# Three of four parts of an MLP's second product done by Strassen's seven products

### Which function is being tuned?

```python
m = rms_norm(h, mlp_norm[i])
h = h + jnp.square(jax.nn.relu(m @ w_mlp_up[i])) @ w_mlp_down[i]
...
return (of.reshape(B, L, D).astype(z.dtype) * jax.nn.silu(z)) @ w_out
```

### Which lines change?

- The second product's first and last groups stay as they were in size. The six groups between them become three super-groups of eight inner tiles. Each is a 2x2 by 2x2 block product done in Winograd's form, with seven products in place of eight: 21 steps, each of four token tiles by a chain of 12 matmuls. All eight banks are used.
- For 12 of the 14 Strassen blocks of the first product, VectorE makes four sums (S1 to S4) of the squared blocks, and seven tiles go to DRAM in place of four.
- Three of the four squared rectifications of such a block, which were one or two operations of VectorE behind the sums, become two operations of ScalarE each (rectify, then square).
- In the second product, the right operands are loaded in blocks of 1 MB into space that the first product leaves. VectorE makes four sums (T1 to T4) of them, and their low parts too; GpSimd makes those of the left operands.
- A term that three quarters of the result share is gathered in `term` and added by twelve operations at the end.
- In the last projection, the sums of squares are put between pieces of two output tiles.

```diff
+    PAIRS = range(2, 14)
+    SUMMED = (("A22", 0, 0), ("A11", 1, 1), ("A12", 5, 3), ("S1", 6, 0), ("S2", 7, 1), ("S3", 8, 2), ("S4", 9, 3))
...
+    ORDER = (("A11", "B11"), ("S1", "T1"), ("A12", "B21"), ("S4", "B22"), ("S3", "T3"), ("S2", "T2"), ("A22", "T4"))
+    GROUPS, PAIRS, PRODUCTS = 3, 4, 7
+    STEPS = GROUPS * PRODUCTS
...
+            def square_inner(b, i):
+                if i == 1:
+                    rectify(b, 1, unit_bank(b, 0)[:])
+                else:
+                    act.wait_ge(post_done, up.post(b, 2 if i == 0 else 3) + 1)
+                    act.wait_ge(inner_stored[i], 16 * up.stored_before(b, i))
+                    nc.scalar.activation(squares[i], unsquared[i // 2], ACT.Relu).then_inc(rectified, 1)
+                act.wait_ge(rectified, 4 * WHOLE + up.BY_ACT * (b - WHOLE) + i + 1)
+                nc.scalar.activation(squares[i], squares[i], ACT.Square).then_inc(act_squared, 1)
...
+            def inner_sums(b):
+                a22, a11, a21, a12 = squares
+                s1, s2, s4 = first_sum[b % 2], second_sum, unsquared[1]
+                dve.wait_ge(act_squared, up.BY_ACT * (b - WHOLE + 1))
+                for step, out, x, y, op in ((6, s1, a21, a22, ALU.add), (7, s2, s1, a11, ALU.subtract),
+                                            (8, a21, a11, a21, ALU.subtract), (9, s4, a12, s2, ALU.subtract)):
+                    dve.wait_ge(post_done, up.post(b, 7 if step == 8 else step))
+                    nc.vector.tensor_tensor(out, x, y, op).then_inc(post_done, 1)
...
+            for step in range(STEPS):
+                what = down.right(step)
+                for t in range(PAIRS):
...
+                    elif what in ("B11", "T2"):
+                        add_to(term[t], n, bank)
+                    else:
+                        row, half = {"B21": (t, 0), "T1": (t + 4, 1), "B22": (t, 1), "T3": (t + 4, 1), "T4": (t + 4, 0)}[what]
+                        add_to(c.H[:, row, cols_of(half)], n, bank)
+                    if step + 2 < STEPS:
+                        right_low(step + 2, t)
+                    if step + 3 in down.summed:
+                        right_sum(step + 3, t)
+                if step == STEPS - 2:
+                    correct()
...
+            for step in range(STEPS):
+                what = down.right(step)
+                fresh = what in ("B11", "T1", "T3", "T2")
+                pe.wait_ge(up_lo_ready, OPERANDS + RAW + PAIRS * (step + 1))
+                pe.wait_ge(right_lo_ready, RIGHT_AT + PAIRS * (step + 1))
+                for t in range(PAIRS):
+                    n = down.PLAIN + PAIRS * step + t
+                    pe.wait_ge(down_added, n - 7)
...
+                    chain(step_bank[n % 8][:], terms, fresh, True, down_ready)
...
             result(0, 0)
-            result(0, 1)
-            for n in range(DH, N):
-                hn.add_square(pe, n)
+            for h in range(DH):
+                result(0, 1 + h // 4, range(2 * (h % 4), 2 * (h % 4) + 2))
+                hn.add_square(pe, DH + h)
             hn.add_epsilon(pe, 1)
-            result(0, 2)
+            result(0, 3, range(0, 5))
             hn.wide(pe, DH)
             hn.wide(pe, DH + 1)
-            result(0, 3)
+            result(0, 3, range(5, KT))
```

More of the change, by code:

```diff
@@ L2065, in __init__ @@
         self.operands = self.units = len(self.operand)
-        steps = [4 if b < self.WHOLE else 9 for b in range(self.BLOCKS)]
+        steps = [4 if b < self.WHOLE else 10 if b in self.PAIRS else 6 for b in range(self.BLOCKS)]
         self.post_first = [sum(steps[:b]) for b in range(self.BLOCKS + 1)]
@@ L2099, in stores @@
     def stores(self, b):
         if b < self.WHOLE:
[L2102 to L2107, removed]
-    def stored_before(self, b, i):
-        slot = self.stores(b)[i][3]
-        return self.stored_upto(b - 1, slot) + sum(x[3] == slot for x in self.stores(b)[:i])
+            return [(x, ("post", self.post(b, i) + 1), i % 2) for i, x in enumerate(self.PLAIN)]
@@ new lines, in stores, with stored_upto @@
+        if b in self.PAIRS:
+            return [(x, self.squared(b, step) if step < 2 else ("post", self.post(b, step) + 1), signal)
+                    for x, step, signal in self.SUMMED]
+        return [(x, self.squared(b, i), i) for i, x in enumerate(self.OUT)]
+    def stored_upto(self, b, signal):
+        return sum(x[2] == signal for y in range(b + 1) for x in self.stores(y))
+    def stored_before(self, b, i):
+        slot = self.slot_of(b, i)
+        return self.stored_upto(b - 1, slot) + (sum(x[2] == slot for x in self.stores(b)[:i]) if b < self.WHOLE else 0)
@@ new lines, with __init__, left, right @@
+class DownPlan:
+    ORDER = (("A11", "B11"), ("S1", "T1"), ("A12", "B21"), ("S4", "B22"), ("S3", "T3"), ("S2", "T2"), ("A22", "T4"))
+    PLACE = {"B11": 0, "T1": 0, "B12": 1, "T3": 1, "B21": 2, "T4": 2, "B22": 3, "T2": 3}
+    TERMS = {"T1": ("B12", "T1"), "T3": ("B22", "T3"), "T2": ("B22", "T1"), "T4": ("B21", "T2")}
+    ROWS = {"B11": (0, 0), "B12": (0, 1), "B21": (1, 0), "B22": (1, 1)}
+    GROUPS, PAIRS, PRODUCTS = 3, 4, 7
+    STEPS = GROUPS * PRODUCTS
+    PLAIN = 2 * TT
+    LAST = PLAIN + STEPS * PAIRS
+    TOTAL = LAST + PLAIN
+    RAWS = 16 + STEPS * PAIRS + 16
+    def __init__(self):
+        self.summed = [s for s in range(self.STEPS) if self.right(s) in self.TERMS]
+    def left(self, s):
+        return self.ORDER[s % self.PRODUCTS][0]
+    def right(self, s):
+        return self.ORDER[s % self.PRODUCTS][1]
+    def done(self, s):
+        return self.PLAIN + self.PAIRS * (s + 1)
+    def free(self, s):
+        return self.done(s - 4) if s >= 4 else self.PLAIN
+    def step(self, g, right):
+        return self.PRODUCTS * g + [x for _, x in self.ORDER].index(right)
+    def sums(self, s):
+        return sum(x < s for x in self.summed) * self.PAIRS
@@ L2172, in residual_to_differential, with raw_step @@
     RAW = 2 * FT * HALVES
[L2173 to L2181, removed]
+    RAWS = down.RAWS
+    STEPS, PAIRS, LAST = down.STEPS, down.PAIRS, down.LAST
+    first_downs = [(t, half) for at in range(0, TT, 4) for half in range(HALVES) for t in range(at, at + 4)]
+    last_downs = [(t, half) for t in range(TT) for half in range(HALVES)]
     def raw_of(q):
-        g, x = divmod(q, RAW)
-        half, y = divmod(x, 2 * FT)
+        half, y = divmod(q % RAW, 2 * FT)
         which, j = divmod(y, FT)
-        return g, which, j, half
+        return which, j, half
+    def raw_step(q):
+        return divmod(q - RAW, PAIRS)
+    raw_kind = lambda q: "first" if q < RAW else "last" if q >= RAW + STEPS * PAIRS else "step"
+    raw_last = lambda q: q - RAW - STEPS * PAIRS
     gate_chunk = lambda half, k: (GATE2_AT if half else GATE_AT) + k
@@ L2340, in unit_bank, with ring_tile @@
             return ((up_bank[0], up_bank[1], up_bank[2], down_bank[0]), down_bank[1:5])[b % 2][i]
[L2342 to L2346, removed]
+        def ring_tile(pos, part, x):
+            if pos % 2:
+                return (w_hi, w_lo)[part][:, int(pos == 1), x]
+            return ((c.Xhi, c.Xlo)[part].halves[1] if pos == 0 else (h_hi, h_lo)[part])[:, x // 2, cols_of(x % 2)]
         def raw_tile(q):
@@ L2353, in raw_part, with right_raw, right_part @@
         def raw_part(q, part):
[L2355 to L2358, removed]
+            if raw_kind(q) == "step":
+                step, j = raw_step(q)
+                return ring_tile(step % 4, part, j)
+            which, j, half = raw_of(q if q < RAW else raw_last(q))
+            if raw_kind(q) == "first":
+                return ring_tile(2 if which else 3, part, HALVES * j + half)
+            return ring_tile((STEPS + which) % 4, part, HALVES * j + half)
+        def right_raw(step, j):
+            return c.spare[:, PAIRS * down.PLACE[down.right(step)] + j]
+        def right_part(step, part, j):
+            return ring_tile(step % 4, part, PAIRS + j)
         def turned_place(i, t, part, k):
@@ L2408, in store_inner @@
             def store_inner(b):
-                for f, h, step, slot in up.stores(b):
-                    sp.wait_ge(post_done, step)
-                    sp.dma_start(d["inner"][2 * b + f][:, cols_of(h)], squares[slot]).then_inc(inner_stored[slot], 16)
+                places = {"A22": squares[0], "A11": squares[1], "A12": squares[3], "S1": first_sum[b % 2],
+                          "S2": second_sum, "S3": squares[2], "S4": unsquared[1]}
+                for what, (maker, count), signal in up.stores(b):
+                    sp.wait_ge(up_signal[maker], count)
+                    if b in up.PAIRS:
+                        src, dst = places[what], d["inner_" + what][b - WHOLE]
+                    else:
+                        src, dst = squares[signal], d["inner"][2 * b + what[0]][:, cols_of(what[1])]
+                    sp.dma_start(dst, src).then_inc(inner_stored[signal], 16)
             def load_raw(q):
-                g, which, j, half = raw_of(q)
```

(201 more changed lines are left out.)

69 lines of the change are left out of this document (39 added, 30 removed).

### What does the profiler show before the change?

The page is one execution under the profiler, slowest core; times in us unless marked ns, Lnnn a source line. Parts: engine busy times, 40 slices in busy tenths (PEclk is TensorE's granted clock), DMA queues, the critical chain, the costliest instruction groups (busy, mean ns, idle before and its releaser), DMA issues. The chain is left out here.

```text
span 2314.4 us, 32355 instructions
## 1 busy us (share of the span) xinstructions
PE 2206.9 (95%) x12108; PEld 1852.5 (80%) x12108; DVE 1258.8 (54%) x2118; ACT 995.3 (43%) x2035; POOL 1018.0 (44%) x863
## 2 busy tenths in 40 slices
PE   6899887999999999999999999999999899999798
PEld 5799746988888888888888878888887788888566
DVE  5555675862776665222225352245411888888645
ACT  6444445872432223312114244333211677777532
POOL 5433342552165555735532244322110677777341
PEclk9999788999999999999999999999999999999899
DMA  5365756631043334523311113367546554451232
GB/s 156 95 168 137 225 199 173 146 99 57 33 132 110 110 110 140 170 73 101 118 55 46 64 37 102 107 208 207 178 137 184 137 136 123 118 143 49 86 121 82
DMA packets 226284, 281.93 MB, mean 122 GB/s; under 512 B 63016, under 2 KB 139192, under 8 KB 226128
## 3 DMA queue, kind: packets, MB, share of 16 engines
q1 hardware_dynamic: 220368, 273.57, 40.5%
q10 hardware_dynamic: 5760, 6.29, 0.8%
HBM read 189.60 MB, written 81.81 MB: 117 GB/s over the span
## 5 line engine op out<-in xcount | busy, mean ns | idle before, releaser
L2975 DVE TENSOR_TENSOR residual<-residual,rm_down 128x512 f32<-128x512 f32 x128 | 87.5, 686 | 231.8 <-PE rm_down L244 231.8
L3684 DVE TENSOR_REDUCE da_low_score<-da_scores 128x1 f32<-128x1280 f32 x128 | 190.0, 1485 | 21.9 <-PE da_scores L3546 21.8
L3665 POOL TENSOR_TENSOR da_prob<-da_prob 128x1280 f32<-128x1280 f32 x64 | 188.8, 2950 | 5.3
L3614 ACT ACTIVATE da_prob<-da_scores,da_low_score 128x1280 f32<-128x1280 f32 x128 | 170.6, 1333 | 13.9 <-DVE da_low_score L3684 13.8
L3663 POOL TENSOR_SCALAR da_prob<-da_prob,da_ratio 128x1280 f32<-128x1280 f32 x64 | 86.0, 1344 | 162.2 <-DVE da_ratio L3692 162.2
L3546 PE MATMUL da_scores<-da_k_hi,da_q 128*128 128x512 f32 (+1 forms) x384 | 149.8, 390 | 5.0 <-ACT da_prob L3614 2.7
L2537 POOL TENSOR_TENSOR rm_w_lo<-rm_stage,rm_w_hi 128x512 fp32r<-128x512 f32 x56 | 73.0, 1314 | 159.8 <-ACT rm_w_hi L2622 159.5
L2557 POOL TENSOR_TENSOR rm_w_lo<-rm_stage,rm_w_hi 128x512 fp32r<-128x512 f32 x64 | 80.8, 1295 | 138.5 <-ACT rm_w_hi L2691 138.5
L3546 PE MATMUL da_scores<-da_k_lo,da_q 128*128 128x512 f32 (+1 forms) x384 | 132.0, 360 | 0.0
L2691 ACT ACTIVATE rm_w_hi<-rm_stage 128x512 fp32r<-128x512 f32 x64 | 38.5, 628 | 194.5 <-PE rm_down L244 159.3
L3699 DVE TENSOR_TENSOR da_aT_lo<-da_turn,da_aT_hi 128x512 fp32r<-128x512 f32 (+1 forms) x192 | 108.9, 595 | 21.1 <-ACT da_aT_hi L3623 18.9
(11 more groups left out here) (571 smaller groups left out, 6918.4 us busy)
## 6 DMA issues: line engine op xcount, KB each, us to landing
rm_stage<-in_w_mlp_up SPq DMA_DIRECT2D x32, 512.0 KB, 4.8
rm_stage<-in_w_mlp_down SPq DMA_DIRECT2D x64, 256.0 KB, 3.1
rm_stage<-inner SPq DMA_DIRECT2D x64, 256.0 KB, 3.0
rm_stage<-in_da_w_in SPq DMA_DIRECT2D x64, 256.0 KB, 3.3
gla_ada_w<-in_ada_w SPq DMA_DIRECT2D x12, 1024.0 KB, 8.2
da_k_hi<-dk_hi SPq DMA_DIRECT2D x32, 320.0 KB, 8.0
da_k_lo<-dk_lo SPq DMA_DIRECT2D x32, 320.0 KB, 9.2
inner<-rm_act_r SPq DMA_DIRECT2D x36, 256.0 KB, 2.0
```

The costliest lines, as they stand in the source:

```text
L2975: nc.vector.tensor_tensor(c.H[:, t, cols_of(half)], c.H[:, t, cols_of(half)], down_bank[n % 5][:], ALU.add).then_inc(down_added, 1)
L3614: nc.scalar.activation(prob[:, n % BUF, z], scores[z][:, 0:K], ACT.Exp, scale=-1.0, bias=low_score[:, n, z:z + 1], accum_out=sums[:, n, z: ...
L3665: nc.gpsimd.tensor_tensor(p0, p0, p1, ALU.add).then_inc(prob_ready, 1)
L3684: nc.vector.tensor_reduce(out=low_score[:, n, z:z + 1], in_=scores[z][:, 0:K], op=ALU.min, axis=AX.X).then_inc(low_score_ready, 1)
```

### How long did it take before?

| what | value |
|---|---|
| time, median of 3 | 2317.79 us (2317.16 to 2320.92) |
| profiled execution: its time, its span | 2316.58 us, 2314.4 us |
| TensorE busy | 2206.9 us, 95% of the span |
| VectorE, ScalarE, GpSimd busy | 1258.8, 995.3, 1018.0 us |
| granted TensorE clock, mean | 0.976 |
| VectorE, tenths busy in slices 12 to 16 of 40 (637 to 926 us) | 7 6 6 6 5 |
| VectorE, tenths busy in slices 17 to 21 (926 to 1215 us) | 2 2 2 2 2 |

### What was expected?

TensorE was taken to set the pace in both MLP products. From 2317.8 us, 32.4 us for removed matmuls came off, 3 us of stalls were added and 3 us for interleaving came off: about 2286 us, range 2275 to 2299 us.

### What happened to the run time?

Faster: a run takes 1.5% less time than it did.

| what | before | after |
|---|---|---|
| time, median of 4 | 2318.18 us (2317.16 to 2320.92) | 2283.14 us (2282.03 to 2286.11) |
| span of the profiled execution | 2314.4 us | 2282.1 us |
| TensorE instructions | 12108 | 11964 |
| VectorE, ScalarE, GpSimd busy | 1258.8, 995.3, 1018.0 us | 1362.4, 1074.1, 1015.1 us |
| first matmul of the second product | 913.3 us | 914.3 us |

The ratio of the times is 0.9849, with a 95% interval of 0.9832 to 0.9866: 35 us less. The spans of the two profiled executions differ by 32.3 us (the kernel before took 2316.58 us in its profiled execution, less than in any of its four timed runs), and the ledger closes on that number: 1.0 us later into the second product, 26.7 us less in it (329.9 against 356.6), nothing up to the last projection, and 6.5 us less there.

What follows compares the result with a forecast made beforehand.

Steps and rivals of the forecast that it cites:

- 144 matmuls at 0.225 us, 32.4 us: Second product: 1152 matmuls of six groups become 1008 in 21 steps, and the 144 fewer save 32.4 us.
- VectorE keeps up in the steps: Second product's 21 steps: VectorE needs 10.1 us in steps with T sums, 6.4 us in others, within TensorE's 10.8 us.
- 3 us of stalls at the start of the steps: Second product: right operands come only when the first product is stored, with VectorE behind that; 3 us allowed.
- No stall in the first product: First product: VectorE gains about 1 us per 18.9 us block; additions delayed some 4 us are needed only at TensorE's sixth unit.
- 3 us from the interleaving in the last projection: Last projection: interleaving fills the 3.5 us wait for low squares and part of 3.7 us at the broadcast; 3 us counted.

### Why was the prediction right in its main term, and where it missed?

**The main cause.** The kernel became 35 us faster (2318.18 to 2283.14 us) mainly because TensorE has 144 matmuls fewer to do in the second product, 32.7 us of work, where it sets the pace with hardly a pause. Another 6.5 us came from the last projection, and 6.0 us were lost at the end of the second product. The prediction said 144 matmuls at 0.225 us, 32.4 us. With 144 matmuls put back alone, their results written over, the kernel took 2314.11 us against 2283.02 us on the same chip, and the stretch of the 21 steps (four chains of 12 matmuls each) grew by 32.6 us. Bank count, operand flow, squares on ScalarE and the order of the last projection stayed changed in that run, and all of it together, its losses counted, left 6.3 us of the gain (2320.41 to 2314.11 us).

**VectorE keeps up in the steps: right.** The prediction gave it 10.1 us of work in a step of 10.8 us where it also makes sums of the right operands. It was busy for 41.7 of 50 us in a window of the steps, and TensorE was idle for none of it. But the 0.92 us taken for an operation on SBUF alone was no constant. Such an operation takes 0.69 us with GpSimd idle and up to 1.78 us with GpSimd at work, and the mean came out at 0.91 to 1.04 us. The 0.92 us was itself such a mean: over its whole run, that line of the kernel before has 16 additions of 0.69 us in the median and 1.76 us at most. The Trainium skill, page "SBUF — State Buffer", section "Who interferes with whom", says that a VectorE instruction with two SBUF inputs contends with a GpSimd instruction that reads SBUF, and one with at most one SBUF input, outside the modes that use two ports, does not. By that rule the additions from PSUM keep their time beside GpSimd; the trace agrees, with 0.68 us for them and 0.91 to 1.04 us for those with both inputs in SBUF. One input is not always enough to be safe: with the gate's splits moved, a scaling of one SBUF tile of 1024 columns took 1.78 in place of 0.74 us while GpSimd subtracted.

**3 us of stalls at the start of the steps: wrong place.** The prediction allowed them because the first right operands are loaded only when the first product is stored. TensorE was busy without a pause from 900 to 1175 us, so there were none. The time was lost at the end, in a term that the sum lacked: the twelve corrections of the residual. They took 20.1 us, since GpSimd subtracted beside them nearly all the time, and the first token norm behind them came 5.8 us late for TensorE (1.8 us before), after which the granted clock was 0.50 (1.2 GHz) from 1203 to 1209 us. With only the splitting of the gate's weights on ScalarE and GpSimd moved out of that stretch, the corrections took 11.3 us, the wait went, and the second product was 8.6 us shorter. The second product gained 26.7 us where the matmuls alone are worth 32.7 us; so against the kernel before, which also waited a little at that place, the loss is 6.0 us.

**No stall in the first product: right, though its reason was wrong.** TensorE waited there for 0.7 us in all, against 0.6 us before. The prediction expected VectorE to be busier by 1 us in each block of 18.9 us. From 720 to 760 us it was busy for 21.3 us, against 26.1 us before, with one instruction more. By line and form from 660 to 905 us, before:

```profile
L2906 DVE TENSOR_TENSOR rm_space<-rm_stage 128x512 f32<-128x512 f32 x25 | 31.3, 1253 | 0.0
...
L2906 DVE TENSOR_TENSOR rm_full<-rm_stage,rm_space 128x512 f32<-128x512 f32 x13 | 23.1, 1778 | 0.0
```

and after:

```profile
L3064 DVE TENSOR_TENSOR rm_space<-rm_stage 128x512 f32<-128x512 f32 x25 | 17.3, 691 | 0.0
L3064 DVE TENSOR_TENSOR rm_full<-rm_stage,rm_space 128x512 f32<-128x512 f32 x13 | 10.0, 770 | 0.0
```

These are the same sums of weights. They now begin at other moments and mostly miss GpSimd's subtractions: in one block they start at 729.4, 730.2, 735.6 and 736.2 us and take 0.69 us at most, while GpSimd subtracts from 731.7 to 734.2 us and again from 737.1 us. As TensorE sets the pace there, it costs and brings nothing.

**3 us from the interleaving in the last projection: mis-sized, 6.5 us measured.** The change puts the sums of squares of the second token half between pieces of output tiles, and the prediction counted 3 us for it, out of the 3.5 us that TensorE waited for the low parts of the squares and part of another wait. That other one, 3.7 us at the first broadcast, stayed as it was. What came beside the recorded wait is the slower clock behind it: in the kernel before it was 0.50 from 2240 to 2244 us, and the sums' matmuls took 0.6 in place of 0.4 us there. With the old order put back alone, that stretch took 37.4 us against 31.0 us.

**The total** of 2286 us came within 3 us of the measured 2283.14 us, in part by luck, as misses cancelled: 3 us of stalls that did not come and 3.5 us more in the last projection, against 6.0 us for the corrections. The terms as written add up to 2285.4 us.

### What carries over to other kernels?

Where TensorE is busy in a whole window at its full clock, matmuls that fall away can be priced by the spacing of their starts (0.227 us here), not by the duration of one (0.389 us). After that, look at the ends of the stretch: a short serial burst on another engine, as the twelve corrections were, is not hidden when the next stage's first operand stands behind it. And give a VectorE operation that reads SBUF twice two prices, alone and beside GpSimd; moving eight of GpSimd's subtractions by some 20 us was worth 7 us of the whole.

### What did the runs show of the hardware?

- Beside steady subtractions of GpSimd, VectorE's additions of 512 columns with both inputs in SBUF are recorded with 1.78 us, against 0.68 us with GpSimd idle. The time by which they are held up counts as busy time in the profile, so a busy share of VectorE can hold waits. GpSimd's own subtractions went to 13.63 / 8 = 1.70 us beside them, and took 1.29 us without.
- A wait of 5.8 us cost 8.6 us: behind it the granted clock was 0.50 for some 6 us, and matmuls started every 0.43 us in place of 0.23 us. Behind a wait of 3.4 us, with the 144 matmuls put back, it was 0.50 as well, from 1234 to 1238 us; around the wait of 1.8 us in the kernel before it stayed at 1.00. The five short waits in the last projection, 3.5 us in all, came with 0.50 from 2216 to 2222 us and cost 6.4 us.
- The profiled executions of kernels with the same code up to the second product came to it between 912.6 and 918.0 us. Why is not shown. A difference of some 5 us in the whole is only read with the stretch that the edit touches.
